# Stick-breaking attention: suffix sums in two rounded passes, values of two heads side by side, mask on the scores

### What is the reference?

```python
z = jnp.einsum('bqhd,bkhd->bhqk', qb, k_all).astype(f32) * scale
causal = k_pos[None, :] < q_pos[:, None]
log_keep = jnp.where(causal, jax.nn.log_sigmoid(-z), 0.0)
after = lax.cumsum(log_keep, axis=3, reverse=True) - log_keep
w = jnp.where(causal, jnp.exp(jax.nn.log_sigmoid(z) + after), 0.0)
return jnp.einsum('bhqk,bkhd->bqhd', w.astype(v_all.dtype), v_all)
```

### What was edited?

- L is split into a high part rounded by GpSimd (`LBH`) and a low part that VectorE subtracts (`LB`, in place). In the sums, blocks of over 128 columns run as two rounded matmuls, high and low; blocks of 128 columns stay exact.
- The mask writes `NEVER`, -1e4, into the scores, once, ahead of L; the masks of L and of the weights are gone.
- Values of two units are multiplied together: their matmuls alternate between output partitions 0 to 63 and 64 to 127.
- Scores run two units ahead, with six buffers. VectorE's order becomes L of u, copy u+2, subtraction u-1, low part of u; ScalarE makes the logarithm of u+1 before the exponential of u-1.

```diff
         A.back(att)
         ZSB = [A.view(1280) for _ in range(3)]
         LB = [A.view(1280) for _ in range(2)]
+        ZSB.append(A.view(1280))
+        A.back(base)
+        LBH = [A.view(1280) for _ in range(2)]
+        assert A.at <= base + 3 * D
+        A.back(mix + 2 * P)
+        ZSB += [A.view(1280) for _ in range(2)]
+        TSUF_R, ONES_R = r32(VEC), r32(CTXR)
         A.back(mix)
...
                 out_dma(pool, O[name + "_prompt"][0, 0].rearrange("(m p) h d -> p m (h d)", p=P), rows_[:, 0:4, :])
                 out_dma(pool, O[name + "_sample"][0, 0].rearrange("p h d -> p (h d)"), rows_[:LS, 4, :])
-            def mask(u, buf, done):
+            def mask(u):
+                pool.wait_ge(z_copied, u + 1)
+                z = ZSB[u % 6]
                 if u < SBH:
                     for kc in range(4):
-                        v = buf[:, OFF[kc]:OFF[kc] + P]
-                        last = pool.affine_select(out=v, in_=v, compare_op=ALU.is_gt, fill=0.0, base=0,
+                        v = z[:, OFF[kc]:OFF[kc] + P]
+                        last = pool.affine_select(out=v, in_=v, compare_op=ALU.is_gt, fill=NEVER, base=0,
                                                   pattern=[[1, P]], channel_multiplier=-1)
                 else:
-                    v = buf[:, 1024:1280].rearrange("p (h t) -> p h t", h=4)
-                    last = pool.affine_select(out=v, in_=v, compare_op=ALU.is_gt, fill=0.0, base=0,
+                    v = z[:, 1024:1280].rearrange("p (h t) -> p h t", h=4)
+                    last = pool.affine_select(out=v, in_=v, compare_op=ALU.is_gt, fill=NEVER, base=0,
                                               pattern=[[0, 4], [1, LS]], channel_multiplier=-1)
-                last.then_inc(done, 1)
-            for u in range(U_ + 1):
-                if u < U_:
-                    pool.wait_ge(sp_raw, u + 1)
-                    mask(u, LB[u % 2], sp_ready)
-                if u >= 1:
-                    pool.wait_ge(w_raw, u)
-                    mask(u - 1, ZSB[(u - 1) % 3], w_ready)
+                last.then_inc(z_masked, 1)
+            mask(0)
+            mask(1)
+            for u in range(U_):
+                pool.wait_ge(sp_raw, u + 1)
+                nc.gpsimd.tensor_copy(r32(LBH[u % 2]), LB[u % 2]).then_inc(lh_ready, 1)
+                if u + 2 < U_:
+                    mask(u + 2)
             pool.wait_ge(ysb_ready, 5)
             pool.wait_ge(out_stored, 16 * KV_STORES)
             nc.gpsimd.memset(XC[:, :, T:TS], 0.0).then_inc(pads, 1)
...
                 nc.scalar.copy(KTA[:, :, b * P:(b + 1) * P],
                                bank(4 + b % 4).rearrange("p (h n) -> p h n", h=4)).then_inc(kt_ready, 1)
+            def softplus_log(u):
+                act.wait_ge(z_masked, u + 1)
+                if u >= 2:
+                    act.wait_ge(s_psum, u - 1)
+                lb = LB[u % 2]
+                nc.scalar.activation(lb, ZSB[u % 6], ACT.Abs).then_inc(z_abs, 1)
+                act.wait_ge(z_abs, u + 1)
+                nc.scalar.activation(lb, lb, ACT.Exp, scale=-1.0).then_inc(z_exp, 1)
+                act.wait_ge(z_exp, u + 1)
+                nc.scalar.activation(lb, lb, ACT.Ln, bias=1.0).then_inc(l_ready, 1)
+            softplus_log(0)
             for u in range(U_ + 1):
-                if u < U_:
-                    act.wait_ge(z_copied, u + 1)
-                    if u >= 2:
-                        act.wait_ge(s_psum, u - 1)
-                    lb = LB[u % 2]
-                    nc.scalar.activation(lb, ZSB[u % 3], ACT.Abs).then_inc(z_abs, 1)
-                    act.wait_ge(z_abs, u + 1)
-                    nc.scalar.activation(lb, lb, ACT.Exp, scale=-1.0).then_inc(z_exp, 1)
-                    act.wait_ge(z_exp, u + 1)
-                    nc.scalar.activation(lb, lb, ACT.Ln, bias=1.0).then_inc(l_ready, 1)
+                if u + 1 < U_:
+                    softplus_log(u + 1)
                 if u >= 1:
                     act.wait_ge(u_ready, u)
-                    nc.scalar.activation(ZSB[(u - 1) % 3], ZSB[(u - 1) % 3], ACT.Exp).then_inc(w_raw, 1)
+                    z = ZSB[(u - 1) % 6]
+                    nc.scalar.activation(z, z, ACT.Exp).then_inc(w_ready, 1)
             act.wait_ge(ysb_ready, 5)
             act.wait_ge(out_stored, 16 * KV_STORES)
...
                 if i % 2:
                     split_low(dve, W_X + i // 2)
+            def z_copy(u):
+                dve.wait_ge(z_psum, u + 1)
+                if u == 4:
+                    dve.wait_ge(out_stored, 16 * KV_STORES)
+                if u >= 6:
+                    dve.wait_ge(pv_psum, 2 * ((u - 6) // 2 + 1))
+                nc.vector.tensor_copy(ZSB[u % 6], ps[:, 0:1280]).then_inc(z_copied, 1)
+            def log_sum(u):
+                dve.wait_ge(l_ready, u + 1)
+                nc.vector.scalar_tensor_tensor(out=LB[u % 2], in0=ZSB[u % 6], scalar=0.0, in1=LB[u % 2],
+                                               op0=ALU.max, op1=ALU.add).then_inc(sp_raw, 1)
+            def log_low(u):
+                dve.wait_ge(lh_ready, u + 1)
+                for k0, k1 in ((0, 896), (1024, 1280)) if u < SBH else ((0, 1280), ):
+                    last = nc.vector.tensor_tensor(r32(LB[u % 2])[:, k0:k1], LB[u % 2][:, k0:k1], r32(LBH[u % 2])[:, k0:k1],
+                                                   ALU.subtract)
+                last.then_inc(ll_ready, 1)
             def u_op(u):
                 dve.wait_ge(s_psum, u + 1)
-                nc.vector.tensor_tensor(ZSB[u % 3], ZSB[u % 3], ps[:, 1536:1536 + 1280], ALU.subtract).then_inc(u_ready, 1)
+                nc.vector.tensor_tensor(ZSB[u % 6], ZSB[u % 6], ps[:, 1536:1536 + 1280], ALU.subtract).then_inc(u_ready, 1)
             def ysb_out(g):
                 if g < 4:
...
                     nc.vector.tensor_copy(YSBT[:, :, LP:T],
                                           bank(6 + g % 2)[:, 0:256].rearrange("p (h t) -> p h t", h=4)).then_inc(ysb_ready, 1)
-            for u in range(U_ + 2):
+            nc.vector.tensor_copy(TSUF_R, TSUF)
+            nc.vector.tensor_copy(ONES_R, ONES)
+            z_copy(0)
+            z_copy(1)
+            for u in range(U_ + 1):
                 if u < U_:
-                    dve.wait_ge(z_psum, u + 1)
-                    if u >= 3:
-                        dve.wait_ge(pv_psum, u - 2)
-                    nc.vector.tensor_copy(ZSB[u % 3], ps[:, 0:1280]).then_inc(z_copied, 1)
-                    dve.wait_ge(l_ready, u + 1)
-                    dve.wait_ge(z_copied, u + 1)
-                    nc.vector.scalar_tensor_tensor(out=LB[u % 2], in0=ZSB[u % 3], scalar=0.0, in1=LB[u % 2],
-                                                   op0=ALU.max, op1=ALU.add).then_inc(sp_raw, 1)
-                if 1 <= u <= U_:
+                    log_sum(u)
+                if u + 2 < U_:
+                    z_copy(u + 2)
+                if u >= 1:
                     u_op(u - 1)
-                done = u - 2 + 1
-                if u >= 2 and done % 2 == 0:
-                    ysb_out(done // 2 - 1)
+                if u < U_:
+                    log_low(u)
+                if u >= 3 and u % 2:
+                    ysb_out(u // 2 - 1)
+            ysb_out(4)
             dve.wait_ge(consts, 6)
             dve.wait_ge(out_stored, 16 * KV_STORES)
...
             def sums(u):
-                pe.wait_ge(sp_ready, u + 1)
+                pe.wait_ge(ll_ready, u + 1)
                 if u >= 1:
                     pe.wait_ge(u_ready, u)
                 nk = 4 if u < SBH else 5
+                high, low = r32(LBH[u % 2]), r32(LB[u % 2])
                 for kc in range(nk):
                     o, n = keycols(u, kc)
                     for j in range(kc, nk):
                         oj, nj = keycols(u, j)
-                        last = nc.tensor.matmul(ps[:, 1536 + o + n - nj:1536 + o + n], TSUF if j == kc else ONES,
-                                                LB[u % 2][:, oj:oj + nj], start=(j == kc), stop=(j == nk - 1))
+                        out = ps[:, 1536 + o + n - nj:1536 + o + n]
+                        if nj == P:
+                            last = nc.tensor.matmul(out, TSUF if j == kc else ONES, LB[u % 2][:, oj:oj + nj],
+                                                    start=(j == kc), stop=(j == nk - 1))
+                        else:
+                            m = TSUF_R if j == kc else ONES_R
+                            nc.tensor.matmul(out, m, high[:, oj:oj + nj], start=(j == kc), stop=False)
+                            last = nc.tensor.matmul(out, m, low[:, oj:oj + nj], start=False, stop=(j == nk - 1))
                 last.then_inc(s_psum, 1)
             def values(u):
-                pe.wait_ge(w_ready, u + 1)
+                pe.wait_ge(w_ready, u + 2)
                 g = u // 2
-                if g >= 2 and u % 2 == 0:
+                if g >= 2:
                     pe.wait_ge(ysb_ready, g - 1)
```

(39 more changed lines are left out.)

### What does the profiler show before the change?

The page is one execution under the profiler, slowest core; times in us unless marked ns, Lnnn a source line. Parts: engine busy times, 40 slices in busy tenths (PEclk is TensorE's granted clock), DMA queues, the critical chain, the costliest instruction groups (busy, mean ns, idle before and its releaser), DMA issues.

```text
span 1354.4 us, 18178 instructions
## 1 busy us (share of the span) xinstructions
PE 1206.1 (89%) x7830; PEld 1069.2 (79%) x7830; DVE 701.1 (52%) x777; ACT 563.4 (42%) x687; POOL 113.8 (8%) x172
## 2 busy tenths in 40 slices
PE   4998999999989699999999898889739999999960
PEld 3996668999967499999899897579728788888850
DVE  6213543663268462323424613522578988888845
ACT  5214452333246342222215423412136777777732
POOL 2000211000035200000000000000010000000003
PEclk8998989999968899999999999989559999999985
DMA  8331000232300023232426512000559999999926
GB/s 277 101 109 62 1 0 15 64 94 60 87 11 2 31 55 86 78 86 86 157 70 214 191 63 78 1 1 1 194 203 353 383 407 399 403 395 388 360 86 203
DMA packets 95317, 198.30 MB, mean 146 GB/s; under 512 B 4280, under 2 KB 71984, under 8 KB 82944
## 3 DMA queue, kind: packets, MB, share of 16 engines
q1 hardware_dynamic: 86672, 167.52, 35.2%
q0 software_dynamic: 6256, 21.16, 4.4%
q10 hardware_dynamic: 2304, 8.39, 1.5%
HBM read 178.41 MB, written 18.65 MB: 145 GB/s over the span
## 4 chain that ended last, share of the span: by engine, by line
PE 69%; DVE 13%; ACT 9%; issue 4%; DMA 3%; POOL 1%; ACTq 0%; POOLq 0%; DVEq 0%
PE ps L1688 44%; PE ps L770 5%; DVE buf_r L712 4%; ACT buf_r L705 4%; PE ps L1776 3%; PE ps L780 2%; PE ps L1876 2%; PE ps L2006 1%; ACT buf_r L404 1%; PE ps L1754 1%; PE ps L1790 1%; DVE buf_r L862 1%; DMA buf<-y_rows,buf 1%; PE ps L642 1%; DVE buf_r L408 1%
## 5 line engine op out<-in xcount | busy, mean ns | idle before, releaser
L1688 PE MATMUL ps<-buf_r,buf_r 128*128 128x288 f32 (+1 forms) x4752 | 611.1, 291 | 8.4 <-DVE buf_r L408 7.0
L1688 PEld LDWEIGHTS ps<-buf_r,buf_r 128*128 128x128 f32 x4752 | 608.3, 189 | 9.6 <-DVE buf_r L408 7.6
L398 DVE TENSOR_TENSOR buf_r<-buf,buf_r 128x2048 fp32r<-128x2048 f32 (+2 forms) x53 | 117.6, 2219 | 245.3 <-ACT buf_r L392 245.3
L712 DVE TENSOR_TENSOR buf_r<-buf,buf_r 128x2048 fp32r<-128x2048 f32 x96 | 213.9, 2285 | 0.0
L770 PE MATMUL ps<-buf_r,buf_r 128*128 128x512 f32 x768 | 186.6, 398 | 2.4 <-DVE buf_r L862 2.4
L705 ACT CAST buf_r<-buf 128x2048 fp32r<-128x2048 f32 x96 | 178.0, 1908 | 0.0
L770 PEld LDWEIGHTS ps<-buf_r,buf_r 128*128 128x128 f32 x768 | 143.2, 190 | 33.6 <-DVE buf_r L862 3.3
L392 ACT CAST buf_r<-buf 128x2048 fp32r<-128x2048 f32 (+2 forms) x53 | 96.6, 1823 | 150.2 <-PE ps L1688 150.2
L780 PE MATMUL ps<-buf_r,buf_r 128*128 128x512 f32 x384 | 93.1, 399 | 1.4 <-DVE buf_r L881 1.4
L780 PEld LDWEIGHTS ps<-buf_r,buf_r 128*128 128x128 f32 x384 | 73.2, 191 | 18.6 <-DVE buf_r L881 1.6
L404 ACT CAST buf_r<-ps 128x1024 fp32r<-128x1024 f32 (+1 forms) x32 | 25.6, 801 | 85.0 <-PE ps L754 60.5
(11 more groups left out here) (274 smaller groups left out, 1104.6 us busy)
## 6 DMA issues: line engine op xcount, KB each, us to landing
buf<-in_w_gate_e SPq DMA_DIRECT2D x32, 1024.0 KB, 8.4
buf<-in_w_up_e SPq DMA_DIRECT2D x32, 1024.0 KB, 7.5
buf<-in_w_down_e SPq DMA_DIRECT2D x32, 1024.0 KB, 7.4
buf<-in_w_in SPq DMA_DIRECT2D x16, 1024.0 KB, 5.6
buf<-in_w_in SPq DMA_DIRECT2D x17, 512.0 KB, 5.3
buf<-in_w_mem_kv SPq DMA_DIRECT2D x8, 1024.0 KB, 5.8
y_rows<-buf ACTq DMA_DIRECT2D x16, 512.0 KB, 9.0
buf<-in_x_prompt SPq DMA_DIRECT2D x8, 512.0 KB, 4.8
```

What stands on the lines that cost most here:

```text
L398: nc.vector.tensor_tensor(r32(raw), raw, w_hi(n), ALU.subtract).then_inc(wl_ready, 1)
L712: nc.vector.tensor_tensor(e_lo(t), e_raw(t), e_hi(t), ALU.subtract).then_inc(wl_ready, 1)
L1688: last = nc.tensor.matmul(out, a, b, start=(k == 0 and j == 0), stop=(k == len(parts) - 1 and j == 2))
```

### What were the times without the change?

| What | Number |
|---|---|
| median of three runs | 1349.79 us (1349.63 to 1353.92) |
| the profiled execution, its span | 1356.14 us, 1354.4 us |
| busy over the span: TensorE, VectorE, ScalarE, GpSimd | 1206.1, 701.1, 563.4, 113.8 us |
| scores to values of the ten units (chain of waits) | 120.87 to 233.52 us |
| TensorE without work after the first scores | 123.27 to 131.38 us |
| granted TensorE clock, 120 to 130, 130 to 140, 140 to 150 us | 0.72, 0.77, 1.00 |
| one VectorE pass over 1,280 columns: copy of scores, L, subtraction | 1.491, 1.492, 1.482 us |
| one ScalarE pass over 1,280 columns; GpSimd's mask of one prompt unit | 1.27 us; 1.04 us |

### What did the forecast say?

A ring of engine orders was taken to bound the stage: about 12 us lost, about 10 returned, so about 2 later, plus 8 for the lower clock: 1360 us, 8 in 10 between 1348 and 1376.

### Did it help?

New time over old: 1.0187, so slower.

The changed kernel took 1377.37 us, median of four runs (1375.86 to 1383.23), against 1351.86 us before on the same chip (1349.63 to 1359.25): ratio 1.0187, 95% interval 1.0136 to 1.0238. It is slower by 25.5 us, where 10 were forecast, and lies just above the stated range of 1348 to 1376.

A forecast was written before the change was run, and what follows sets the result against it.

The forecast's parts named there:

- The ring: VectorE and TensorE orders: scores, copy, subtraction, low part, sums never overlap; about 11 us a head, for 9.18.
- The savings on TensorE: Matmuls per prompt head: sums 2.8 us for 4.53; values 2.3 a pair for 4.6; TensorE alone 6.3 a head.
- the price of the clock: Sums after TensorE's rests of some 4.4 us: half of ten turns pay 1.65 us, 8 us added.
- one long rest of TensorE: Kernel before: sums after this rest took 6.18 us, 1.65 above later ones; basis for the clock's cost.
- the 2 of the forecast: Stage end at full clock: seven heads lose about 12 us, other savings return about 10, about 2 us later.
- strongest way to the other side: Copy of scores u+2 runs under sums, VectorE bounds at 6.3 us a head: 1327 us; faster by over 0.3%: 0.13.

The follow-up runs named there:

- the run with filled rests: Changed kernel, order kept, with 18 constant matmuls of 128 columns (10 in the last two turns) between scores u+2 and sums u on TensorE: 1366.66 us, ratio 1.0101.

### Why the direction was right and the size was not

**Main cause.** In the changed kernel VectorE was told to copy the scores of unit u+2 before it subtracts the sums of u-1 and makes the low part of u. TensorE makes those scores only after sums u-1, and cannot start sums u without the low part. So scores, copy, subtraction, low part and sums run one after another, and TensorE rests 4.3 us in each turn; and in those rests its clock falls to 1.2 GHz, so that the matmuls of the turn are slow as well. With the copy moved behind the low part, and nothing else altered, the kernel took 1332.0 us instead of 1377.4, less than the 1351.9 to 1352.5 us that the kernel before took beside them.

**The ring: right.** It was forecast from the written orders. At the full clock, which the run with filled rests shows, a turn took 9.71 us, 11.99 with a pair of values, so 10.85 on average, for the "about 11" of the forecast and 9.18 before. Subtraction 0 shows it best: its sums had ended at 144.16, but it began at 147.96, behind the copy, which had to wait for scores until 146.55. The Trainium skill, page "TensorE: Matmul & The Clock Gate", section "Architectural detail: the array is 16× 32×32, not 1× 128×128", states that VectorE's queue is strictly first in, first out; the trace agrees, with these 3.8 us.

**The savings on TensorE: right.** Two-pass sums at the full clock take 3.03 us a prompt head (2.8 estimated, 4.53 before) and 3.85 in a sample unit (3.7 estimated); two heads' values side by side take 2.30 us (2.3 estimated, 4.6 before). They did not shorten the stage, since the ring, and no longer TensorE alone, set its pace.

**The step that failed: the price of the clock.** The forecast added 2 us for the longer turns at the full clock and 8 us for the lower clock, for which it let half of ten turns pay 1.65 us each. In fact every turn paid, and other matmuls than the sums paid as well. The eight prompt sums took 4.4 to 5.5 us each, 39.3 us together for 24.2 at 3.03: 15.0 lost. The two sample sums took 10.4 us for 7.7: 2.7. That is 1.8 us a turn, near the 1.65 of the forecast, but in ten turns and not in five. The rest it had left out. Scores 1 and 2, before any sum, took 4.54 and 4.64 us for 2.36: 4.5. Sample scores took 11.7 us for 9.2 (by 4.61 in the run with the copy moved), and the last values 4.10 for 2.55: 4.1. Together that is an estimate of about 26 us.

The 1.65 us were read from the first sums of the kernel before, behind what was called one long rest of TensorE, 123.27 to 131.38 us. That reading was wrong: TensorE made scores 1 there. Its rests were 1.6 and 1.9 us, and those scores were slow too, 4.63 us:

```profile
124.84 4.63 PE L1754 MATMUL ps<-buf,buf 64*128 64x512 f32 x8 [1.58 <-DVE buf L1451]
```

They cost nothing there, because the chain to the first sums went through VectorE, ScalarE and GpSimd. In the changed kernel scores 1 and 2 stand in the chain.

The stage grew by 28.6 us over the stage before as it ran. With 26 for the clock, a little over 2 are left, the 2 of the forecast, but that agreement is luck. The stage before held some 5 us of lower clock itself: its first sums took 6.18 us for 4.53, its first sample scores 5.59 for 4.62, and the sums behind these 6.83 for 4.53:

```profile
192.63 5.59 PE ps L1762 x40
198.23 6.83 PE ps L1776 x20
```

With the full clock on both sides the changed stage would by these estimates be some 7 us longer, and the lower clock added some 21. At the full clock the turns are as long as forecast. A part of the 7 that the forecast had not counted is the start: sums 0 began 17.7 us after the first scores, which would be some 13 at the full clock, against 10.5 before, because the copy of scores 2 and the rounding and low part of unit 0 now come ahead of them.

The same in one number from a run: over five turns the ring took 64.1 us, and 53.1 with the rests filled and the granted clock at 1.00, so 11 us of these turns were the clock's, 2.2 a turn. Before, the five turns took 43.6. The Trainium skill, page "TensorE: Matmul & The Clock Gate", section "HAM oscillation — how this bites in real kernels", describes a loop of short bursts of matmuls with waits for DMA between them, in which the clock falls anew in every turn. The trace agrees, with waits for VectorE in place of DMA: none of the eight prompt sums ran wholly at the full clock, as the shortest took 4.43 us for 3.03.

**The total.** Of the 28.6 us, 9.4 came back in the profiled execution, because a stretch of small router matmuls far behind took 21.6 us at a clock of 0.51 in the profiled run before and 12.2 us at 1.00 in the one after. The spans of the two executions differ by 22.0 us, so everything else together took some 3 us more. With the filled rests and with the exact sums these matmuls ran at the full clock too, and with the copy moved all but the last of them. Whether the change itself brings that about was not tried, and it stays open. The medians differ by 25.5 us.

**The rivals.** That rounding, a fourth VectorE pass or the second matmul pass cost the time by themselves is refuted by the kernel with the copy moved: all of them are in it, and it took 1332.0 us. The changed order with exact sums and none of them still took 1379.9 us, so the order alone is enough. The forecast's strongest way to the other side was that the copy of scores runs under the sums and VectorE bounds the stage, with 6.3 us a head and 1327 us in all. In the changed kernel as written the copy does not run there. With the copy moved it does, and the time comes near, 1332.0 us with turns of 7.2 us; VectorE was busy 9.45 us of the ten from 160 to 170, but TensorE and GpSimd stood in the chain too.

### What carries over to other kernels?

Before counting what each engine saves, write down each engine's order for one turn and look for a ring: an instruction that waits for work which another engine does only after the result that stands behind it. A reordering can lengthen the turn although every engine has less to do, and one call moved is enough to open it. If the ring gives TensorE rests like these, of 3 to 4.3 us, count the lower clock in every turn, and for every group of matmuls that starts behind a rest, not in half of the turns. When a rest is read from a trace, look at the engine's own timeline: the chain of waits leaves out work that nothing waited for.

### What did the runs show of the hardware that was not expected?

- The clock can fall without a rest. With the rests filled, TensorE was busy throughout 200 to 210 us, and the granted clock there was 0.66; it was running the sample scores when the clock fell, 40 matmul instructions of 64 columns on 64 rows, which took 5.98 us, for 4.61 in the run with the copy moved. The kernel before shows it too: TensorE was busy throughout 190 to 200 us, with the same scores, and the clock there was 0.80.
- GpSimd's mask of one prompt unit took 1.04 us in most turns, but 3.18 us in the changed kernel where VectorE ran its low part and the next logarithm sum beside it, SBUF to SBUF. With the copy moved, where VectorE is busier, the eight masks took 16.4 us together instead of 11.6. That VectorE's work is the cause was not tried by itself.

The timeline of the kernel after shows that long mask, with VectorE's passes around it:

```profile
138.00 1.51 DVE L1463 TENSOR_TENSOR buf_r<-buf,buf_r 128x896 fp32r<-128x896 f32 x2
138.23 3.18 POOL L1177 TENSOR_SCALAR_AFFINE_SELECT buf<-buf 128x128 f32<-128x128 f32 x4 [2.86 <-DVE buf L1453]
139.43 1.57 DVE L1457 SCALAR_TENSOR_TENSOR buf<-buf,buf 128x1280 f32<-128x1280 f32 x1
```
